# The shifted copies for the width-31 convolution: from sixteen on-chip transfers to one write to device memory and four reads

## Chip, cores and metric

One Trainium2 chip, 8 cores, each with its own sequence of the prompt batch (2048 tokens) and its own 16 of the 128 sample sequences (8 tokens each). All weights are read by every core. The cores exchange nothing. The metric is device time in microseconds of the slowest core.

## What is computed

Two layers. In each, x is normalised, projected by w_in (1024 to 2560 columns) and shared out to four mixers of 256 channels: a gated convolution of width 3 (A), pooling over windows of 2 to 16 (B), an HGRN2 recurrence (C), and a Conformer convolution module (D). The mixers' outputs go through w_out, and a SwiGLU block of hidden width 2816 follows. Only mixer D bears on the change:

```python
u = d_a * jax.nn.sigmoid(d_g)
yd, buf = causal_dwconv(u, s_conf[:, l], conf_dw[l])      # depthwise, width 31, 256 channels
yd = jax.nn.silu(layernorm(yd + conf_b[l], conf_ln_g[l], conf_ln_b[l]))
```

## The kernel before, in words

Channels lie on the 128 partitions, tokens along the rows. A layer is cut into 4 tiles (g = 0 to 7 over both layers) of 544 columns: 512 prompt tokens and 32 sample tokens. A tile passes through the mixer steps and then the feed-forward steps; the feed-forward steps of tile g - 1 are interleaved with the mixer steps of tile g on each engine, by the digits of PLACES, which say how many mixer steps go before each feed-forward step. Tile 0 has no feed-forward work beside it. Each engine runs its list in order, and semaphores (tallies with named counts) order the engines among each other.

The width-31 convolution of the prompt part runs on TensorE. A channel group c (128 channels, two of them) is cut into 4 blocks b of 32 channels. A matmul over 128 partitions handles 4 taps at once: partition 32 s + i of UDX[:, c, b] holds channel 32 b + i shifted by s columns, and DWX holds diagonal blocks of taps. Eight matmuls q, 4 columns apart, cover 32 taps:

```python
for q in range(8):
    for b in range(4):
        mm = pe.matmul(f[32 * b:32 * b + 32], DWX[:, (c * 4 + b) * 8 + q, :], UDX[:, c, b, 4 * q:4 * q + 512], q == 0, q == 7)
```

The steps in question, for each tile g and group c:

- dg, da (projections on TensorE; sigmoid on ScalarE, L101): VectorE's da multiplies both into UDp[:, c], 128 rows of 542 bf16 values (30 carried over and 512 new), and marks ("udp", g, c). UDp lies in the buffer FFR, and the profile names it so: UDX<-FFR is the copy, and "FFR<-pf,FFR 128x512 bf16" the product.
- spread_ud on SP's queue, for c = 0 and then c = 1: it waits for ("udp", g, c) and for the end of the last tile's convolution ("Dc", g - 1, c), and issues 16 DMAs that copy 32 rows each from UDp to UDX, one for each shift s and block b. All 16 count on udx_in[c].
- (cv, g, c) on TensorE waits for udx_in[c]. Between (cv, g, 0) and (cv, g, 1) stands (ca, g, 1), a small step of mixer C.
- Then ScalarE evicts with the bias (z), and layer norm follows (zb, ln1 to ln4).

SP's list goes in order, so what stands behind a wait of SP waits with it. For tile i: from i = 2 on, for each of 8 row blocks, the load of x for tile i and the store of tile i - 2; the load of the HGRN states; spread_ud for both groups; in tiles 3 and 7 the stores of mixer states and, in tile 3, the loads for the next layer; then the store of HGRN states, which waits for ("stf", i, 1). The weights come on GpSimd's queue, 256 KB at a time into a ring of 9 slots (WR): the first time in float32 from the inputs, with a bf16 copy stored to wb in device memory, later from wb. In the profile q0 is GpSimd's DMA queue and q1 is SP's.

Every DMA of the kernel is issued in Engine.dma (L131), every matmul in L95, every activation in L101, every product of two tensors on VectorE in L104; go by the tiles' names.

Of the kernel before, what the change touches and what calls it, by code (L numbers as in the profile page):

```python
# [7 lines left out]
BF16 = mybir.dt.bfloat16  # L8
AF = mybir.ActivationFunctionType
ALU = mybir.AluOpType  # L10
# [309 lines left out]
def build_program():  # L320
    nc = bass.Bass("TRN2", target_bir_lowering=False)
# [4 lines left out]
    def dout(name, shape):  # L326
        return nc.dram_tensor(name, shape, F32, kind="ExternalOutput").ap()
# [23 lines left out]
    conf_sT = dout("conf_sT", [128, 2, 2, 16, 30])  # L351
    hgrn_sT = dout("hgrn_sT", [128, 2, 16, 2, 64])
    x1_d = nc.dram_tensor("x1", [128, NTILE, 8, W], F32).ap()
    wb_d = nc.dram_tensor("wb", [2, 96, 128, 1024], BF16).ap()

    with ExitStack() as es:
# [18 lines left out]
        UDX = sb("UDX", [128, 2, 4, 540], BF16)  # L375
# [55 lines left out]
        UDp, off = carve(FFR, off, [2, 542], BF16)  # L431
# [19 lines left out]
        T1s, off = carve(MR, off, [4, 23], F32)  # L451
        T2s, off = carve(MR, off, [4, 23], F32)
# [16 lines left out]
        pe_done, act_done, dve_done = Tally("pe_done"), Tally("act_done"), Tally("dve_done")  # L469
        w_in_slot = [Tally("w_in_slot%d" % i, 16) for i in range(NSLOT)]  # L470
        cst_in, par_in, pw_in, id_in = [Tally(n_, 16) for n_ in ("cst_in", "par_in", "pw_in", "id_in")]
        x_in = [[Tally("x_in%d_%d" % (b_, k), 16) for k in range(8)] for b_ in range(2)]
        x_out = [Tally("x_out%d" % k, 16) for k in range(8)]
        sa_in, sb_in, sd_in = Tally("sa_in", 16), Tally("sb_in", 16), Tally("sd_in", 16)
        sh_in = [Tally("sh_in%d" % i, 16) for i in range(2)]
# [2 lines left out]
        csa_out, csb_out, csd_out = Tally("csa_out", 16), Tally("csb_out", 16), Tally("csd_out", 16)  # L478
        hp_out = Tally("hp_out", 16)
        wb_out = [Tally("wb_out%d" % i, 16) for i in range(NWB)]  # L480
        udx_in = [Tally("udx_in%d" % c, 16) for c in range(2)]
        outs = x_out + hs_out + [cpa_out, cpb_out, cpd_out, csa_out, csb_out, csd_out, hp_out]
        tallies = [pe_done, act_done, dve_done] + w_in_slot + [cst_in, par_in, pw_in, id_in, sa_in, sb_in, sd_in]
        tallies += [t for b_ in x_in for t in b_] + sh_in + udx_in + wb_out + outs
        mbank, fbank = Banks(PM), Banks(PF)

        def spare(g):
# [458 lines left out]
        def vector(dve):  # L946
# [91 lines left out]
            def pb(g, c):  # L1038
                t, pp, ps_ = g % NTILE, PBp[:, c], PBs[:, c]
                iw = CST[:, C_IW + c:C_IW + c + 1]  # L1040
                if c == 1:
                    dve.wait_ge(dve_done, ("t2", g, c))
                    dve.tt(T1[:, 7:527], T2[:, 7:527], T2[:, 3:523], ALU.add).then_inc(dve_done, ("t3", g, c))
                    dve.wait_ge(dve_done, ("t2s", g, c))
                    dve.tt(T1s[:, :, 7:23], T2s[:, :, 7:23], T2s[:, :, 3:19], ALU.add).then_inc(dve_done, ("t3s", g, c))
                    dve.wait_ge(dve_done, ("t3", g, c))
                    dve.tt(T2[:, 15:527], T1[:, 15:527], T1[:, 7:519], ALU.add).then_inc(dve_done)
                    dve.wait_ge(dve_done, ("t3s", g, c))
                    dve.tt(T2s[:, :, 15:23], T1s[:, :, 15:23], T1s[:, :, 7:15], ALU.add).then_inc(dve_done, ("t2s", g, c))
                dve.wait_ge(dve_done, ("t2s", g, c))  # L1050
                for lo, hi, Tw, Ts in ((0, 64, T1, T1s), (64, 128, T2, T2s)):
                    dve.stt(prompt(PL[lo:hi, c]), halves(Tw[lo:hi, 15:527]), iw[lo:hi], halves(pp[lo:hi, 15:527]), ALU.mult,
                            ALU.subtract).then_inc(dve_done)
                    dve.stt(PL[lo:hi, c, 256:288].rearrange("p (j t) -> p j t", t=8), Ts[lo:hi, :, 15:23], iw[lo:hi],
                            ps_[lo:hi, :, 15:23], ALU.mult, ALU.subtract).then_inc(dve_done)
                    if t == 0:
                        dve.tt(T16[lo:hi, :], Tw[lo:hi, 15:31], CST[lo:hi, C_RC + 16 * c:C_RC + 16 * c + 16], ALU.mult).then_inc(
                            dve_done, ("t16", g, c, lo))
                        dve.wait_ge(dve_done, ("t16", g, c, lo))
                        dve.tt(PL[lo:hi, c, 0:16], T16[lo:hi, :], pp[lo:hi, 15:31], ALU.subtract).then_inc(dve_done)  # L1060
                dve_done.mark(("pl", g, c))
                if g == NTILE:
                    dve.wait_ge(cpb_out, ("cpb", 0))
                dve.copy(CARB[:, c, :], pp[:, 512:527]).then_inc(dve_done)
                dve.copy(STGB[:, c, 4 * t:4 * t + 4], ps_[:, :, 8:23]).then_inc(dve_done, ("stgb", g, c), ("plend", g, c))
# [246 lines left out]
        def sync(sp):  # L1312
            def load_x(g, k):
                src = xT if g < NTILE else x1_d
                if g >= NTILE:
                    sp.wait_ge(x_out[k], ("x", g - NTILE))
                sp.dma(XB[g % 2][:, k], src[:, g % NTILE, k, :]).then_inc(x_in[g % 2][k], ("x", g))

            def store_x(g, k):
                dst = x1_d if g < NTILE else yT  # L1320
                sp.dma(dst[:, g % NTILE, k, :], FF[:, k]).then_inc(x_out[k], ("x", g))

            def spread_ud(g, c):
                sp.wait_ge(dve_done, ("udp", g, c))
                if g == 0:
                    sp.wait_ge(dve_done, "udx0")
                else:
                    sp.wait_ge(pe_done, ("Dc", g - 1, c))
                for s in range(4):
                    n = 540 if s < 3 else 539  # L1330
                    for b in range(4):
                        sp.dma(UDX[32 * s:32 * s + 32, c, b, 0:n], UDp[32 * b:32 * b + 32, c, s:s + n]).then_inc(udx_in[c], ("udx", g))

            def load_states(l):
                sp.dma(STGA[:], sconv[:, l]).then_inc(sa_in, ("sa", l))
                sp.dma(STGB[:], spool[:, l]).then_inc(sb_in, ("sb", l))
                sp.dma(STGD[:], sconf[:, l]).then_inc(sd_in, ("sd", l))

            sp.dma(PAR[:], par_d).then_inc(par_in, "par")
            for k in range(8):  # L1340
                load_x(0, k)
            sp.dma(CST[:], cst_d).then_inc(cst_in, "cst")
            load_states(0)
            sp.wait_ge(dve_done, ("H", 0, 7))
            for k in range(8):
                load_x(1, k)
            for i in range(2 * NTILE + 2):
                l, t = i // NTILE, i % NTILE
                if i >= 2:
                    for k in range(8):  # L1350
                        sp.wait_ge(dve_done, ("x4", i - 2, k))
                        if i < 2 * NTILE:
                            load_x(i, k)
                        store_x(i - 2, k)
                if i >= 2 * NTILE:
                    continue
                if i >= 2:
                    sp.wait_ge(hs_out[i % 2], ("hs", i - 2))
                sp.dma(STT[:, i % 2], shgrn[:, l, 4 * t:4 * t + 4]).then_inc(sh_in[i % 2], ("sh", i))
                for c in range(2):  # L1360
                    spread_ud(i, c)
                if t == NTILE - 1:
                    sp.wait_ge(dve_done, ("stga", i, 1))
                    sp.dma(conv_pT[:, l], CARA[:]).then_inc(cpa_out, ("cpa", l))
                    sp.dma(conv_sT[:, l], STGA[:]).then_inc(csa_out, ("csa", l))
                    sp.wait_ge(dve_done, ("stgb", i, 1))
                    sp.dma(pool_pT[:, l], CARB[:]).then_inc(cpb_out, ("cpb", l))
                    sp.dma(pool_sT[:, l], STGB[:]).then_inc(csb_out, ("csb", l))
                    sp.wait_ge(dve_done, ("stgd", i, 1))
                    sp.dma(conf_pT[:, l], UDT[:]).then_inc(cpd_out, ("cpd", l))  # L1370
                    sp.dma(conf_sT[:, l], STGD[:]).then_inc(csd_out, ("csd", l))
                    if l == 0:
                        sp.wait_ge(csa_out, ("csa", 0))
                        sp.wait_ge(csb_out, ("csb", 0))
                        sp.wait_ge(csd_out, ("csd", 0))
                        load_states(1)
                sp.wait_ge(dve_done, ("stf", i, 1))
                sp.dma(hgrn_sT[:, l, 4 * t:4 * t + 4], STT[:, i % 2]).then_inc(hs_out[i % 2], ("hs", i))
                if t == NTILE - 1:
                    sp.wait_ge(dve_done, ("se", i, 3))  # L1380
                    sp.dma(hgrn_pT[:, l], SS[:]).then_inc(hp_out, ("hp", l))
            for t in outs:
                t.mark("end")
                sp.wait_ge(t, "end")
# [153 lines left out]
```

## Time and profile before

| | |
|---|---|
| median of 3 runs | 1689.64 us (1687.6 to 1891.82) |
| profiled execution, its own time | 1688.21 us |
| its slowest core's span (core 1) | 1686.7 us; the eight cores 1682.4 to 1686.7 |
| granted TensorE clock, mean | 0.976 to 0.980 of full speed |
| busy in the span: TensorE, VectorE, ScalarE, GpSimd | 94%, 50%, 44%, 31% |
| DMA queues q0 (GpSimd), q1 (SP) | 59.2% and 9.8% of 16 engines' time |

The profile is of one execution on the slowest core, and times in it count from the start of its span. The 1.5 us between span and time lie outside the recorded instructions.

### The profile page before, as it was taken

Reading aid. Unit: us, or ns where it says so; the run is one execution under the profiler, and the core shown is the slowest. Engines: PE = TensorE matmul, PEld = TensorE weight load, DVE = VectorE, ACT = ScalarE, POOL = GpSimd, SP = SyncE. Lnnn points to the kernel's source line nnn. Section 1 sums busy time; section 2 is a strip of 40 time slices with the busy share of each in tenths; the row PEclk is TensorE's granted clock in tenths of the full one; section 3 lists DMA queues with packets and bytes.
Section 4 is the critical chain, followed back from the end, with each engine's and each line's share of the span. In section 5 each row is a group of like instructions: output and inputs, shape, how many; then the busy total and the mean of one; then the engine's idle time right before and its main releaser. Section 6 shows DMA issues by size and latency. Waiting matters only on the chain.

```text
span 1686.7 us, 37948 instructions; the slowest of 8 cores (1682.4 to 1686.7 us)
## 1 busy us (share of the span) xinstructions
PE 1582.3 (94%) x14064; PEld 1280.3 (76%) x14064; DVE 838.8 (50%) x1790; ACT 744.2 (44%) x1173; POOL 516.9 (31%) x966
## 2 busy tenths in 40 slices
PE   5756999999999999999999999999999999999995
PEld 3534877888878877888778888788877888788884
DVE  4745553435553565445653755535654455535212
ACT  2545356333555325543356435553255533564111
POOL 3401433323234333323423233122233422222220
PEclk9957999999999999999999999999999999999998
DMA  9923897876669867648956697676588975545542
GB/s 218 245 71 107 192 205 183 157 208 208 165 147 193 284 172 204 162 144 251 220 167 169 198 235 187 122 130 225 158 190 201 216 245 142 151 125 161 173 133 91
DMA packets 127060, 301.71 MB, mean 179 GB/s; under 512 B 23424, under 2 KB 36864, under 8 KB 126592
## 3 DMA queue, kind: packets, MB, share of 16 engines
q0 software_dynamic: 90688, 246.67, 59.2%
q1 hardware_dynamic: 36192, 52.60, 9.8%
q8 instruction: 117, 1.92, 0.5%
q14 instruction: 63, 0.52, 0.1%
HBM read 289.30 MB, written 70.97 MB: 214 GB/s over the span
## 4 chain that ended last, share of the span: by engine, by line
PE 83%; ACT 7%; DVE 5%; issue 3%; DMA 1%; SPq 1%; DVEq 0%; ACTq 0%
PE pf L95 53%; PE pm L95 30%; ACT L101 3%; SPq L131 1%; ACT RSTM L101 1%; DVE NTMP L112 1%; DMA XB<-xT 1%; ACT TMPF L101 1%; DVE H L112 1%; ACT MR L101 1%; ACT KTOK L101 1%; DVE FFR L104 1%; DVE MR L112 0%; ACT FFR L101 0%; DMA UDX<-FFR 0%
## 5 line engine op out<-in xcount | busy, mean ns | idle before, releaser
L95 PE MATMUL pf<-HF,WR 128*128 128x272 bf16 x5632 | 674.3, 280 | 7.6 <-ACT TMPF L101 6.9
L95 PEld LDWEIGHTS pf<-HF,WR 128*128 128x128 bf16 x5632 | 546.3, 98 | 116.8 <-issue 16.8
L131 POOL DMA_DIRECT2D WR<-wb x530 | 284.7, 539 | 750.4 <-PE pf L95 437.3
L95 PE MATMUL pf<-ACTB,WR 128*128 128x272 bf16 x2816 | 332.9, 279 | 0.0
L95 PEld LDWEIGHTS pf<-ACTB,WR 128*128 128x128 bf16 x2816 | 274.1, 98 | 51.7 <-issue 1.4
L95 PE MATMUL pm<-H,WR 128*128 128x272 bf16 x2240 | 275.1, 283 | 13.5 <-ACT FFR L101 3.9
L104 DVE TENSOR_TENSOR ACTB<-pf,TMPF 128x544 bf16<-128x544 f32 x176 | 127.4, 724 | 293.1 <-PE pf L95 222.2
L95 PEld LDWEIGHTS pm<-H,WR 128*128 128x128 bf16 x2240 | 218.0, 98 | 66.4 <-issue 25.0
L101 ACT ACTIVATE TMPF<-pf 128x544 f32<-128x544 f32 x176 | 109.6, 623 | 305.3 <-PE pf L95 283.3
L101 ACT ACT_TABLE_LOAD x116 | 148.8, 1283 | 66.4 <-PE pm L95 38.1
L101 ACT ACTIVATE MR<-pm 128x544 f32<-128x544 f32 (+4 forms) x184 | 94.6, 524 | 180.2 <-PE pm L95 180.0
L95 PE MATMUL pm<-MIX,WR 128*128 128x272 bf16 x1024 | 122.2, 282 | 2.5 <-ACT MR L101 1.8
L112 DVE SCALAR_TENSOR_TENSOR NTMP<-MR,PAR,RSTM 128x544 f32<-128x544 f32 x64 | 49.9, 780 | 140.3 <-ACT RSTM L101 140.3
L95 PEld LDWEIGHTS pm<-MIX,WR 128*128 128x128 bf16 x1024 | 100.2, 98 | 23.5 <-issue 4.4
L131 POOL DMA_DIRECT2D wb<-WR x174 | 96.6, 555 | 64.6 <-DMA WR<-w_in_u 35.5
L101 ACT ACTIVATE FFR<-pf 128x544 f32<-128x544 f32 x64 | 39.8, 622 | 136.1 <-PE pf L95 136.1
L101 ACT ACTIVATE SQM<-XB 128x544 bf16<-128x544 f32 x128 | 79.8, 652 | 36.1 <-DVE XB L104 24.8
L95 PE MATMUL pm<-SQM,ONEB 128*128 128x272 bf16 x448 | 66.0, 295 | 29.0 <-ACT SQM L101 28.4
L131 POOL DMA_DIRECT2D WR<-w_down_u x96 | 51.0, 535 | 130.3 <-PE pf L95 65.1
L95 PEld LDWEIGHTS pm<-SQM,ONEB 128*128 128x128 bf16 x448 | 42.6, 99 | 46.8 <-issue 39.3
L112 DVE SCALAR_TENSOR_TENSOR NTMP<-FFR,PAR,RSTF 128x544 f32<-128x544 f32 x64 | 49.8, 779 | 49.4 <-ACT RSTF L101 49.4
L112 DVE SCALAR_TENSOR_TENSOR HF<-XB,PAR,RSTM 128x544 bf16<-128x544 f32 x64 | 45.2, 781 | 51.2 <-ACT RSTM L101 51.2
(124 smaller groups left out, 1281.7 us busy)
## 6 DMA issues: line engine op xcount, KB each, us to landing
WR<-wb POOLq DMA_DIRECT2D x498, 256.0 KB, 3.8
wb<-WR POOLq DMA_DIRECT2D x158, 256.0 KB, 6.6
WR<-w_down_u POOLq DMA_DIRECT2D x64, 256.0 KB, 5.8
WR<-w_gate_u POOLq DMA_DIRECT2D x43, 256.0 KB, 6.0
WR<-w_up_u POOLq DMA_DIRECT2D x43, 256.0 KB, 6.3
WR<-w_in_u POOLq DMA_DIRECT2D x40, 256.0 KB, 9.2
XB<-xT SPq DMA_DIRECT2D x32, 272.0 KB, 9.7
x<-FFR SPq DMA_DIRECT2D x32, 272.0 KB, 9.1
```

Of the source, the lines that this page charges most:

```text
L95: return Ins(self.h and self.h.matmul(out, lhsT=lhsT, rhs=rhs, start=start, stop=stop))
L101: return Ins(self.h and self.h.activation(out=out, in_=in_, func=func, **kw))
L104: return Ins(self.h and self.h.tensor_tensor(out=out, in0=in0, in1=in1, op=op))
L112: return Ins(self.h and self.h.scalar_tensor_tensor(out=out, in0=in0, scalar=scalar, in1=in1, op0=op0, op1=op1))
L131: return Ins(self.h and self.h.dma_start(out=out, in_=in_))
```

## The change

For each tile and group, UDp[:, c] is written as it is, 128 rows of 542 values, to a new tensor ud in device memory; SP waits for that write to land; then four DMAs, one for each shift s, read it back. The read for shift s fills the 32 partitions 32 s to 32 s + 31 with all four blocks, so it moves 128 rows of 540 values (539 for s = 3) that start s values into the stored row. SP also waits, from tile 1 on, for the last tile's reads before it writes ud again. In VectorE's step pb a key of the tally has another name for the second group.

```diff
+    ud_d = nc.dram_tensor("ud", [2, 128, 542], BF16).ap()
...
+        ud_out = [Tally("ud_out%d" % c, 16) for c in range(2)]
...
-                    dve.tt(T2s[:, :, 15:23], T1s[:, :, 15:23], T1s[:, :, 7:15], ALU.add).then_inc(dve_done, ("t2s", g, c))
-                dve.wait_ge(dve_done, ("t2s", g, c))
+                    dve.tt(T2s[:, :, 15:23], T1s[:, :, 15:23], T1s[:, :, 7:15], ALU.add).then_inc(dve_done, ("t4s", g, c))
+                dve.wait_ge(dve_done, ("t4s" if c == 1 else "t2s", g, c))
...
                 else:
                     sp.wait_ge(pe_done, ("Dc", g - 1, c))
+                    sp.wait_ge(udx_in[c], ("udx", g - 1))
+                sp.dma(ud_d[c], UDp[:, c]).then_inc(ud_out[c], ("ud", g))
+                sp.wait_ge(ud_out[c], ("ud", g))
                 for s in range(4):
                     n = 540 if s < 3 else 539
-                    for b in range(4):
-                        sp.dma(UDX[32 * s:32 * s + 32, c, b, 0:n], UDp[32 * b:32 * b + 32, c, s:s + n]).then_inc(udx_in[c], ("udx", g))
+                    rows = bass.AP(tensor=ud_d.tensor, offset=ud_d.offset + c * 128 * 542 + s, ap=[[542, 32], [32 * 542, 4], [1, n]])
+                    sp.dma(UDX[32 * s:32 * s + 32, c, :, 0:n], rows).then_inc(udx_in[c], ("udx", g))
```

## Rows read from the trace of the kernel before

**Rows 1.** The page: its head and table 1 (busy us, share, instructions).

```profile
span 1686.7 us, 37948 instructions; the slowest of 8 cores (1682.4 to 1686.7 us)
...
PE 1582.3 (94%) x14064; PEld 1280.3 (76%) x14064; DVE 838.8 (50%) x1790; ACT 744.2 (44%) x1173; POOL 516.9 (31%) x966
```

**Rows 2.** The page: the chain that ended last, by engine.

```profile
PE 83%; ACT 7%; DVE 5%; issue 3%; DMA 1%; SPq 1%; DVEq 0%; ACTq 0%
```

**Rows 3.** What PE waited for: us in total, times, longest.

```profile
PE pm L95 <- DMA UDX<-FFR: 6.2, 1, 6.2
...
PE pm L95 <- DMA WR<-w_in_u: 1.2, 1, 1.2
```

**Rows 4.** Timeline of tile 0: start us, length us, engine, operation, count.

```profile
59.97 23.20 SPq L131 DMA_DIRECT2D UDX<-FFR  x32
...
67.79 0.78 DVE L104 TENSOR_TENSOR FFR<-pf,FFR 128x512 bf16<-128x512 f32 x2
...
79.04 1.91 PE L95 MATMUL pm<-UDX,DWX 128*32 128x512 bf16 x32 [1.08 <-ACT MR L101]
...
82.64 0.41 PE L95 MATMUL pm<-MR 64*64 64x64 bf16 x8 [0.20 <-DVE AT L104]
...
89.29 3.60 PE L95 MATMUL pm<-UDX,DWX 128*32 128x512 bf16 x32 [6.24 <-DMA UDX<-FFR]
```

**Rows 5.** Stretches: us, busy us of each engine, PEclk, DMA share, GB/s.

```profile
81.00:89.30 8.30, 1.21 (x23) 0.70 (x22) 1.75 (x8) 2.32 (x5) 2.70 (x5) 0.67 1.08 245
89.30:93.00 3.70, 3.59 (x32) 1.20 (x32) 0.00 (x0) 0.00 (x0) 0.00 (x0) 0.50 0.97 217
```

**Rows 6.** DMA from 59.9 to 63.8 us: packets of each queue.

```profile
DMA packets 350, 0.81 MB, mean 209 GB/s; under 512 B 45, under 2 KB 45, under 8 KB 350
...
q0 software_dynamic: 350, 0.81, 105.0%
```

**Rows 7.** DMA from 63.8 to 88.5 us: queues, issues (median landing).

```profile
q0 software_dynamic: 2196, 5.14, 90.9%
q1 hardware_dynamic: 1536, 1.11, 16.6%
...
UDX<-FFR SPq DMA_DIRECT2D x20, 33.8 KB, 5.9
```

**Rows 8.** DMA from 32 to 50 us, while x tiles are loaded.

```profile
q0 software_dynamic: 1021, 2.42, 59.7%
q1 hardware_dynamic: 1052, 2.04, 41.2%
```

**Rows 9.** DMA from 98 to 180 us, engines mostly idle: issues, landing.

```profile
STT<-shgrn SPq DMA_DIRECT2D x1, 256.0 KB, 3.4
...
hgrn_sT<-STT SPq DMA_DIRECT2D x1, 256.0 KB, 2.3
```

**Rows 10.** The x loads issued from 20 to 59 us.

```profile
L131 SPq DMA_DIRECT2D XB<-xT x8: 328/606/759, 27.3 to 31.5; - x8
...
DMA to landing us min/median/max: 8.4/15.3/21.7
```

**Rows 11.** Timeline of tile 1.

```profile
210.20 22.92 SPq L131 DMA_DIRECT2D UDX<-FFR  x32
...
240.09 1.91 PE L95 MATMUL pm<-UDX,DWX 128*32 128x512 bf16 x32 [0.43 <-ACT KTOK L101]
```

**Rows 12.** DMA from 210 to 234 us (tile 1), then 839 to 863 (tile 4).

```profile
q0 software_dynamic: 1390, 3.15, 64.8%
...
UDX<-FFR SPq DMA_DIRECT2D x24, 33.8 KB, 4.1
...
q0 software_dynamic: 1736, 4.87, 76.4%
```

**Rows 13.** The page: traffic of device memory.

```profile
HBM read 289.30 MB, written 70.97 MB: 214 GB/s over the span
```

**Rows 14.** All instructions that touch UDX: DMA landing.

```profile
DMA to landing us min/median/max: 1.9/4.2/7.2
```

More of the change, by code:

```diff
@@ L483, in build_program @@
         tallies = [pe_done, act_done, dve_done] + w_in_slot + [cst_in, par_in, pw_in, id_in, sa_in, sb_in, sd_in]
-        tallies += [t for b_ in x_in for t in b_] + sh_in + udx_in + wb_out + outs
+        tallies += [t for b_ in x_in for t in b_] + sh_in + ud_out + udx_in + wb_out + outs
         mbank, fbank = Banks(PM), Banks(PF)
```

## Prediction

> **What bounds the kernel now.** The first view to read is the head of the page: TensorE (PE) has matmuls in flight for 1582.3 of 1686.7 us [rows 1]. The second is the chain that ended last: it lies on PE for 83% of the span and on the DMA that fills UDX for about 0% of it [rows 2]. So a transfer can matter only where PE itself waits for it, and the third view, PE's own waits, says where that is: in one place in the whole execution, 6.2 us long [rows 3]. All else that the change touches is hidden work.
>
> The timeline of tile 0 shows that place [rows 4]. SP issues the 32 on-chip copies of both channel groups from 59.97 to 83.17 us, 0.73 us each. The first group's convolution (cv, 0) starts at 79.04 and has no such wait. The second group's product is ready at 67.79 + 0.78 = 68.57, its last copy is issued just before 83.17, and PE, done with the step before at 82.64 + 0.41 = 83.05, starts (cv, 1) at 89.29. Over these 8.3 us PE is busy 1.21 us; the granted clock falls to a mean of 0.67 and stands at 0.50, the 1.2 GHz level, while the convolution runs [rows 5]: its 32 matmuls take 3.60 us, those of (cv, 0) took 1.91. The wait thus costs 6.2 us and 1.7 us more behind it. ScalarE and PE do nothing else in between, so nothing that is already late hides there. 7.9 us, 0.5% of the time, is the most that the change can give.
>
> **The change, part by part.** Removed for each of the 16 pairs of tile and group: 16 issues on SP. Added: one write of 128 rows, a wait of SP for its landing, four reads of 128 rows. Rows moved grow from 512 to 640. Issue time is 5 x 0.73 = 3.6 in place of 11.6 us. The wait for the last tile's UDX that is added on SP costs nothing: PE waited for that semaphore before the convolution whose end SP waits for one line earlier. The renamed tally key in pb leaves the same numbers to be waited for. Both are costed at nothing, and there is nothing they could uncover.
>
> What decides is when the second group's last read lands. Two things set this: how long a DMA on SP's queue (q1) takes to start, and how fast its packets get through engines that also serve the weights (q0).
>
> The start, under load: SP's first copy is issued at 59.97, and until 63.8 all 350 packets on the engines are q0's [rows 6]: 3.9 us. From there to 88.5 q1 has 1536 packets and q0 2196, which hold 90.9% of the engines [rows 7]. A q0 packet takes 0.909 x 16 x 24.7 / 2196 = 0.164 us, a q1 packet (two data packets and a small one per copy and engine) 0.166 x 16 x 24.7 / 1536 = 0.043 us. From the last packet to PE's start are 89.29 - 88.5 = 0.8 us.
>
> The rate when q1 has a backlog, which this change makes: while the eight x tiles are loaded, from 32 to 50 us, q0 moves 1021 packets and q1 1052 [rows 8]. They take turns, one to one. (The Trainium skill, DMA: Bandwidth & Descriptors, Queues, rings and completion order, says that an engine goes round its queues packet by packet; by that rule the trace agrees, 1021 against 1052.) So a backlogged q1 packet costs 0.164 + 0.043 = 0.21 us. A DMA of 128 rows is 8 data packets and one small one for each of 16 engines: 9 x 0.21 = 1.9 us; four reads 7.6 us.
>
> Tile 0 with these numbers. First group: write issued 59.97, packets 63.9 to 65.8, landed 66.6. Reads issued from 66.6 to 69.5, packets from 70.5 to 78.1, landed 78.9; (cv, 0) wants them at 79.04 and hardly waits. Second group: product ready at 68.57, SP free at 69.5, write issued there. But q1's ring is served in order, and the first group's reads stand ahead of it till 78.1: written by 80.0, landed 80.8. That is the wait that takes the place of the issues: before, nothing of the second group had to land before its copies could start. Reads start 3.9 us later at 84.7, end 92.3, landed 93.1. (cv, 1) starts at 93.1 in place of 89.3: 3.8 us later. The clock is at its low level either way, so the convolution still takes 3.60. If (cv, 0) came 1 us late, that would vanish in the same wait, as PE is idle from 83.05.
>
> What the trace of before doesn't show is a DMA of this size from or to device memory, on q1, under this load. Bounds: with idle engines a store of 256 KB landed in 2.3 us and a load in 3.4 [rows 9]. Then the second group is there at 68.6 + 2.3 + four issues of 0.73 + 3.4 = 77.2, before PE asks at 83.05, and all 7.9 us are won. At the other end stand the x loads, the same kind of DMA with twice the bytes and both queues full: the quickest landed after 8.4 us and the slowest after 21.7, which I take for the first and the last, issued 4.2 us later [rows 10], so (4.2 + 21.7 - 8.4) / 7 = 2.5 us for each further one. That gives the first group at 59.97 + 8.4 + 8.4 + 3 x 2.5 = 84.3, the second group's write at 86.8 and its reads at 86.8 + 8.4 + 7.5 = 102.7; but q0's burst is over by about 93, so I end this at 98, 8.7 us late. I take 3.8, since the load in this stretch is that of rows 7 and the packets are of half the size of x's.
>
> Tiles 1 to 7: the order repeats. In tile 1, SP starts at 210.20 and (cv, 1) at 240.09, 29.9 us later, after a wait on ScalarE alone [rows 11]; the other six have the same order. On the timetable of tile 0 the second group lands 93.1 - 60.0 = 33.1 us after the start, 3.2 too late. But q0 holds only 64.8% of the engines in tile 1 and at most 76.4% (tile 4), and a copy lands in 4.1 us there against 5.9 in tile 0 [rows 12, 7]. With a start of 3.9 - 1.8 = 2.1 us and 0.65 x 0.164 + 0.043 = 0.15 us a packet (9 in 1.3 us, 36 in 5.4 us): first write landed at 4.2, its reads' packets end at 11.7, second write landed at 13.8, reads landed at 13.8 + 2.1 + 5.4 + 0.8 = 22.1. 7.8 us are to spare, more than the 3.5 of before (last copy issued at 22.3, 4.1 to landing). Bounds per tile: 0 to 3.2 us. q0 comes in bursts, which can fill the second half of a tile's stretch; I take 1 us for all seven tiles, and 7 x 3.2 = 22 as the upper bound.
>
> Behind SP's new waits stand, on SP: the other group's DMAs (counted above), in tiles 3 and 7 the state stores (SP comes to them a little earlier than now), then the hgrn store and the x loads, which both wait for work far later in the tile. None has a waiter that near. On POOL's queue nothing moves, but q1's burst takes turns with the weights: 10 DMAs x 1.9 = 19 us of a tile's packets that came more evenly before; two writes in it, 3.8 us, are new. PE's waits for weights come to 1.2 us in all [rows 3], so I add nothing; if that cover were gone, one late weight tile would be a wait of the size of one DMA, 2 us. Device memory: 128 rows x 1084 B x 16 = 2.2 MB written and 8.8 MB read, 11 on top of 289.30 + 70.97 MB [rows 13], 3%; costed at nothing for the same reason.
>
> Sum: 3.8 + 1.0 = +4.8 us on the profiled execution's own 1688.2 us (span 1686.7 and 1.5 around it), which lies 1.4 below the median of 1689.6: 1693.0 us. A measurement of this kernel can tell about 2% (34 us) from no change.
>
> **Rivals.** First, coalescing wins. For it: copies of 34 KB took 23 us to issue for 1.1 MB. Against it: a second start of 3.9 us and the ring order. If the load hurts less than in rows 7, so that the second group is there at 77 to 88 us, the gain is 1.3 to 7.9: 1680 to 1687. The Trainium skill (DMA: Bandwidth & Descriptors, Anatomy of one DMA) has about 2.0 us plus bytes over 436 GB/s for each DMA, most of it the receipt of the write, and its Rules for kernel authors advise merging transfers under 64 KB: by that the second group would be there at about 76 us and the full gain made. Row 7's 5.9 us for 34 KB disagrees while the weights stream. Chance 0.28.
>
> Second, the steady tiles begin to wait: device memory is slow under this traffic on q1. It decides where the second group lands more than 29.9 us after SP's start. On the tile 0 timetable all seven pay 3.2: 1688.2 + 3.8 + 22 = 1714. Chance 0.12 for 1699 to 1722. On the timetable of the x loads (rows 10) the second group lands 42.7 us after the start, 12.8 late in each tile and then a convolution at the low clock (1.7 more): 1688.2 + 8.7 + 7 x 14.5 = 1798, slower by 6%. Against it: q1's landings between 1.9 and 7.2 us over the whole execution, 4.2 in the middle [rows 14]. Chance of more than 1722: 0.05.
>
> Third, the change does nothing that shows: in tile 0 the serial write and the faster issue cancel within 1 us and no other tile waits: 1687 to 1691, around 1689. Chance 0.15.
>
> **How the numbers follow.** The forecast's own case (tile 0 later by 1 to 9 us, other tiles 0 to 2) has 0.40 and spans 1690 to 1699. Leaving out its rivals' outer ends, the range is 1681 to 1709. Faster by over 2% would need 34 us where at most 7.9 are there: 0.01. Slower by over 2%: 0.05. Within: 0.94.
>
> **What would show it.** In the profile after: (cv, 1) of tile 0 starting near 93 us with PE waiting for UDX some 10 us; the second group's write landing near 81 though issued near 69.5; no wait of PE for UDX in tiles 1 to 7; SP's issues down from 256 to 80. Wrong: (cv, 1) at 83 us with a clock that stays up; reads with larger packets than the rows of 1080 B (then the turns with q0 cost less and the first rival wins); waits for UDX in steady tiles; or a PE that waits for weights where q1 bursts.

## Result and profile after

Measured: 1720.3 us, median of 4 runs (1716.9 to 1729.9), against 1689.6 of before. The ratio is 1.019, 95% interval 1.0148 to 1.0233: some 31 us slower, clear of noise, outside the stated range (1681 to 1709) and far from the predicted 1693. Of the rivals it is the second, the steady tiles that begin to wait, at a price near its lower figure (1714). In some executions the cores of one half of the chip ran at a lower granted clock, as in the 1891.82 us in the table of before; the ratios leave such executions out.

The page of the slowest core after, core 2, its head and chain (compare [rows 1, 2]; the slowest core of before was core 1):

```profile
span 1718.5 us, 37802 instructions; the slowest of 8 cores (1696.9 to 1718.5 us)
...
PE 1590.4 (93%) x14064; PEld 1282.5 (75%) x14064; DVE 838.8 (49%) x1790; ACT 744.9 (43%) x1173; POOL 516.2 (30%) x966
...
PE 75%; DMA 11%; ACT 5%; DVE 4%; issue 3%; SPq 1%; DVEq 0%; POOL 0%; ACTq 0%; POOLq 0%
PE pf L95 49%; PE pm L95 25%; DMA ud<-FFR 5%; DMA UDX<-ud 4%; DMA WR<-w_in_u 3%; ACT L101 2%; SPq L131 1%; DVE NTMP L112 1%; ACT RSTM L101 1%; ACT TMPF L101 1%; DVE FFR L104 1%; ACT MR L101 0%; DMA XB<-xT 0%; ACT KTOK L101 0%; DVE XB L104 0%
```

Five per cent of the chain is the write to ud and four the reads of it; before, UDX's copies were on it for about none. What PE waited for, on core 2 after, then on the same core before (us in total, times, longest):

```profile
PE pm L95 <- DMA UDX<-ud: 29.8, 6, 10.6
...
PE pm L95 <- DMA WR<-w_in_u: 5.1, 4, 2.4
...
PE pf L95 <- DMA WR<-w_in_u: 3.5, 2, 1.8
```

```profile
PE pm L95 <- DMA UDX<-FFR: 5.0, 2, 3.7
...
PE pm L95 <- DMA WR<-w_in_u: 2.5, 1, 2.5
```

The core's span grew from 1685.4 to 1718.5, by 33.1 us. Waits for UDX account for 24.8, waits for weights for 8.6 - 2.5 = 6.1, and PE's busy time rose by 6.0 (1584.4 to 1590.4) because the convolution after a wait runs at the 1.2 GHz level; smaller waits that shrank make up the other 4 us. The other cores waited for UDX 14.4 to 27.7 us, in three to five places.

Tile 0 after, the answer to [rows 4]:

```profile
59.60 0.33 SPq L131 DMA_DIRECT2D ud<-FFR  x1
...
68.16 2.58 SPq L131 DMA_DIRECT2D UDX<-ud  x4
...
70.84 0.91 SPq L131 DMA_DIRECT2D ud<-FFR  x1
...
84.57 3.60 PE L95 MATMUL pm<-UDX,DWX 128*32 128x512 bf16 x32 [3.59 <-DMA UDX<-ud]
...
86.67 2.12 SPq L131 DMA_DIRECT2D UDX<-ud  x4
...
101.25 3.29 PE L95 MATMUL pm<-UDX,DWX 128*32 128x512 bf16 x32 [10.62 <-DMA UDX<-ud]
```

The first group's write lands at 68.1, 8.5 us after its issue. The second group's is issued at 70.84 and SP gets past it at 86.67, after 15.8 us. Its reads go out at once and land at 101.1. PE waits twice, and both convolutions run at the low clock. Tile 1 (the answer to [rows 11]) and the waits of tiles 5 and 6:

```profile
221.55 0.32 SPq L131 DMA_DIRECT2D ud<-FFR  x1
...
228.91 2.24 SPq L131 DMA_DIRECT2D UDX<-ud  x4
...
231.35 0.34 SPq L131 DMA_DIRECT2D ud<-FFR  x1
...
239.22 4.75 SPq L131 DMA_DIRECT2D UDX<-ud  x4
...
256.16 3.61 PE L95 MATMUL pm<-UDX,DWX 128*32 128x512 bf16 x32 [5.21 <-DMA UDX<-ud]
```

```profile
1086.85 3.38 PE L95 MATMUL pm<-UDX,DWX 128*32 128x512 bf16 x32 [1.87 <-DMA UDX<-ud]
```

```profile
1295.85 3.32 PE L95 MATMUL pm<-UDX,DWX 128*32 128x512 bf16 x32 [6.11 <-DMA UDX<-ud]
```

In tile 1, 34.5 us pass from SP's first issue to the landing, where 29.9 are there; in tile 6 it is 35.5. Tiles 2, 4 and 7 have no such wait on this core, tile 3 one of 2.4 us.

The engines' queues while the first group's reads and the second group's write pass in tile 0 (72 to 84 us), and in tile 1 while the second group's reads are out (239 to 256 us); columns packets, MB, share of 16 engines, as in [rows 7]:

```profile
q0 software_dynamic: 773, 1.81, 76.9%
q1 hardware_dynamic: 703, 0.68, 24.6%
```

```profile
q0 software_dynamic: 1053, 2.32, 73.7%
q1 hardware_dynamic: 576, 0.55, 15.0%
```

In tile 0 a q1 packet now takes 0.246 x 16 x 12 / 703 = 0.067 us and a q0 packet 0.769 x 16 x 12 / 773 = 0.191, so one turn of both is 0.26 us, where the prediction had 0.21 from [rows 7]. In tile 1 q0 holds 73.7% of the time over the 17 us in which the 576 packets of the second group's reads get through. The turns are not one to one there: from 242.5 to 255.5 us, when all but two of these packets move, q0 has 932 packets and q1 574. Why q0 gets more than its turn is not shown.

### The profile page after: what moved, and what is told of

The parts are those of the page before. It is cut to its first block, busy times and chain, and to the rows that moved or that the text cites. A ratio compares the mean times of both kernels' runs of the same rounds, so it can differ in the third digit from the quotient of the medians.

```text
span 1718.5 us, 37802 instructions; the slowest of 8 cores (1696.9 to 1718.5 us)
## 1 busy us (share of the span) xinstructions
PE 1590.4 (93%) x14064; PEld 1282.5 (75%) x14064; DVE 838.8 (49%) x1790; ACT 744.9 (43%) x1173; POOL 516.2 (30%) x966
## 4 chain that ended last, share of the span: by engine, by line
PE 75%; DMA 11%; ACT 5%; DVE 4%; issue 3%; SPq 1%; DVEq 0%; POOL 0%; ACTq 0%; POOLq 0%
PE pf L95 49%; PE pm L95 25%; DMA ud<-FFR 5%; DMA UDX<-ud 4%; DMA WR<-w_in_u 3%; ACT L101 2%; SPq L131 1%; DVE NTMP L112 1%; ACT RSTM L101 1%; ACT TMPF L101 1%; DVE FFR L104 1%; ACT MR L101 0%; DMA XB<-xT 0%; ACT KTOK L101 0%; DVE XB L104 0%
## 5 line engine op out<-in xcount | busy, mean ns | idle before, releaser
L101 ACT ACTIVATE SQM<-XB 128x544 bf16<-128x544 f32 x128 | 80.1, 652 | 35.4 <-DVE XB L104 24.8
```

What stands on the lines that cost most here:

```text
L101: return Ins(self.h and self.h.activation(out=out, in_=in_, func=func, **kw))
```

## Experiments

Ratios are to runs of the kernel before on the same chip, with 95% intervals; its median was 1688.3 to 1689.0 there. The rival causes: (A) the write that must land first, the order in q1's rings and the turns with q0; (B) reads from device memory slow in themselves; (B2) the extra traffic; (C) full engines, whatever the ring; (D) for tile 0, the engines rather than SP's issue.

**e1, the reads without the write.**

```diff
-                sp.dma(ud_d[c], UDp[:, c]).then_inc(ud_out[c], ("ud", g))
-                sp.wait_ge(ud_out[c], ("ud", g))
...
+            for c in range(2):
+                sp.dma(ud_d[c], UDX[:, c].rearrange("p b n -> p (b n)")[:, 0:542]).then_inc(ud_out[c], ("ud", 0))
```

> The four reads of each group stay, but from a ud that is written once at the start with zeros: no write and no wait of SP in the tiles (so the prompt part of mixer D convolves zeros). Theory A (the serial write and the ring order cost the time; the reads by themselves are no worse than the copies): in tile 0 the second group's reads are issued at about 70 us and have landed by 84 to 88, at or before the 89 of before; no wait for UDX in tiles 1 to 7; 1682 to 1690 us. Rival B (reads from device memory are slow in themselves beside the weights): the wait of tile 0 stays over 5 us and some of tiles 1, 5, 6 still wait; 1698 us or more.

Measured 1691.4 us, 1.0009 [0.9992, 1.0026]. PE never waits for UDX, on any core. So the reads fit, even in the busy tiles; rival B is out. But the time is 1 us above A's band, and the gain that theory A gave in tile 0 isn't there either: on the slowest core

```profile
PE pm L95 <- DMA WR<-w_in_u: 7.8, 3, 3.1
...
PE pf L95 <- DMA WR<-w_in_u: 0.7, 3, 0.3
```

PE waits 8.5 us for weights, and comes to the first convolution at 87.7 in place of 79.0 (83.8 to 87.7 on the eight cores, where it was 76.6 to 80.2). The likely reading is that the reads' burst takes from the weights what it wins for UDX.

**e2, the write without its wait, beside the on-chip copies.**

```diff
+                if g > 0:
+                    sp.wait_ge(ud_out[c], ("ud", g - 1))
+                sp.dma(ud_d[c], UDp[:, c]).then_inc(ud_out[c], ("ud", g))
                 for s in range(4):
                     n = 540 if s < 3 else 539
                     for b in range(4):
                         sp.dma(UDX[32 * s:32 * s + 32, c, b, 0:n], UDp[32 * b:32 * b + 32, c, s:s + n]).then_inc(udx_in[c], ("udx", g))
```

> The kernel before with its sixteen on-chip copies, and the write to ud ahead of them that nobody waits for. Theory A: the write's packets cost only their turns, some 2 us in the ring ahead of the copies: 1688 to 1694 us. Rival B2 (it is the extra traffic to device memory that holds up q0 and q1): waits of PE for weights and UDX grow by several us in the steady tiles; 1700 us or more.

Measured 1692.1 us, 1.0016 [1.0001, 1.0031]. The write's traffic costs some 3 us (0.2 to 5.2 by the interval), within the band of A. Neither half of the change costs more than that alone, so the rest of the 31 us comes with the wait between them.

**e3, both writes ahead of the reads.**

```diff
+            def write_ud(g, c):
+                sp.wait_ge(dve_done, ("udp", g, c))
+                if g > 0:
+                    sp.wait_ge(udx_in[c], ("udx", g - 1))
+                sp.dma(ud_d[c], UDp[:, c]).then_inc(ud_out[c], ("ud", g))
...
+                for c in range(2):
+                    write_ud(i, c)
                 for c in range(2):
                     spread_ud(i, c)
```

spread_ud keeps the wait for the write and the four reads.

> The kernel after with one thing changed: SP issues both groups' writes, and only then the reads of the first and of the second group. Theory A (ring order): the second group's write lands some 8 us after its issue, as the first does (in the kernel after it took 15.8 us in tile 0 behind the first group's reads); in tile 0 (cv, 1) starts near 95 in place of 101 us, steady tiles wait 0 to 2 us in all; 1700 to 1708 us. If the ring order is not what makes the second write late, the time stays at 1715 to 1722.

Measured 1697.8 us, 1.0050 [1.0033, 1.0067], 2 us better than the expected band: this reordering takes back 22 of the 31 us. Tile 0 on its slowest core (core 3), and how long its DMAs took to land (median, us):

```profile
59.33 8.91 SPq L131 DMA_DIRECT2D ud<-FFR  x2
...
68.33 11.43 SPq L131 DMA_DIRECT2D UDX<-ud  x8
...
85.25 3.60 PE L95 MATMUL pm<-UDX,DWX 128*32 128x512 bf16 x32 [6.26 <-DMA UDX<-ud]
...
95.36 3.60 PE L95 MATMUL pm<-UDX,DWX 128*32 128x512 bf16 x32 [4.40 <-DMA UDX<-ud]
```

```profile
ud<-FFR SPq DMA_DIRECT2D x1, 135.5 KB, 8.2
```

The row of SP that begins at 59.33 holds both writes, the second issued some 8.6 us after the first. The first lands after 8.2 us (above), the second after 8.8 and not after 15.8 (the second row here, of DMAs issued from 60 to 100 us):

```profile
UDX<-ud SPq DMA_DIRECT2D x6, 135.0 KB, 12.1
...
ud<-FFR SPq DMA_DIRECT2D x1, 135.5 KB, 8.8
```

**e4, wide rows.** ud is stored by partition, four blocks side by side, and a read takes one run of 4330 bytes for each of 32 partitions (UDX has rows of 542 for it); the write is four DMAs.

```diff
-                sp.dma(ud_d[c], UDp[:, c]).then_inc(ud_out[c], ("ud", g))
+                for b in range(4):
+                    by_block = bass.AP(tensor=ud_d.tensor, offset=ud_d.offset + c * 128 * 542 + b * 542, ap=[[4 * 542, 32], [1, 542]])
+                    sp.dma(by_block, UDp[32 * b:32 * b + 32, c]).then_inc(ud_out[c], ("ud", g))
...
+                    rows = bass.AP(tensor=ud_d.tensor, offset=ud_d.offset + c * 128 * 542 + s, ap=[[4 * 542, 32], [1, 4 * 542 - s]])
```

> The kernel after with ud stored as 32 rows of four blocks, so that a read is 32 rows of 4330 bytes in place of 128 rows of 1080 (the write is four DMAs of 32 rows for that). Theory A (turns by packets with q0): a read has 3 packets for each engine in place of 9, four reads 12 turns of about 0.3 us, 4 us in place of some 9; first group landed some 5 us sooner, second group 10 us sooner; in tile 0 (cv, 1) at 88 to 92 us, no waits in steady tiles; 1688 to 1697 us. Rival B (bytes from device memory or the start of each DMA set the pace): within 4 us of the kernel after, 1714 to 1722 us.

Measured 1694.5 us, 1.0029 [1.0011, 1.0047]. The same bytes in a quarter of the read rows take back 26 of the 31 us. In tile 0 (slowest core, 4) the second convolution starts at 92.1, where it was 101.3. Steady tiles were expected not to wait, but on this core PE still waits 3.0 us in tile 1. The queue of SP from 64 to 92 us there:

```profile
q1 hardware_dynamic: 667, 1.31, 18.7%
```

That is 1.31 MB in 0.187 x 16 x 28 = 84 us of the engines' time, 16 KB per us; in the kernel after (72 to 84 us, above) it was 0.68 MB in 47 us, 14 KB per us. The bytes take about as long as before, so they are not the price. What went with the short rows is q0's turns between them.

**e5, writes first and wide rows together.** The edit is that of e3 and that of e4.

> Writes first and wide rows together. Measured so far: writes first alone 1697.8, wide rows alone 1694.5 us, before 1688.3. Theory A (ring order and turns by packets are two shares of the same delay, behind the serial write): no waits in steady tiles, in tile 0 (cv, 1) at 84 to 88 us; 1686 to 1692 us. If the two removed the same microseconds, the time stays at 1693 to 1696.

Measured 1688.6 us, 0.9997 [0.9987, 1.0007]: the time of the kernel before. The two overlap (22 and 26 of 31). Not all waits are gone: on the slowest core (7) PE waits for UDX 6.4 us, all of it in tile 0, where (cv, 1) starts at 89.2 and not at 84 to 88; three cores have no such wait at all.

**e6, the write and its wait ahead of the sixteen copies.**

```diff
                 sp.dma(ud_d[c], UDp[:, c]).then_inc(ud_out[c], ("ud", g))
                 sp.wait_ge(ud_out[c], ("ud", g))
...
-                    sp.dma(UDX[32 * s:32 * s + 32, c, :, 0:n], rows).then_inc(udx_in[c], ("udx", g))
+                    for b in range(4):
+                        sp.dma(UDX[32 * s:32 * s + 32, c, b, 0:n], UDp[32 * b:32 * b + 32, c, s:s + n]).then_inc(udx_in[c], ("udx", g))
```

> The write and SP's wait for it stay as in the kernel after, and the sixteen on-chip copies of before follow in place of the four reads. Theory A: the write and its wait (8 us for the first group, some 7 for the second) and twice 11.6 us of issue stand in one line on SP, so the second group lands 8 + 12 + 7 + 12 + 4 = 43 us after the start where 29.9 are there: 13 us late in each of seven tiles and 17 in tile 0, and convolutions at the low clock: 1770 to 1810 us. Rival (SP's wait is cheap, and it is the reads behind each other in the ring that cost): within 1700 to 1730 us.

Measured 1763.0 us, 1.044 [1.0421, 1.0458] (two executions), some 7 us under the expected band and far from the rival's. PE waits for UDX 67 us on the slowest core. With the wait in SP's line the issue time of sixteen copies, harmless before, costs 43 us more than that of four reads: the merging in the change is real, and its wait eats more than it gives.

**e7, the second group's write on ScalarE's queue.**

```diff
             def p1c(g, p):
+                if p == 0:
+                    act.wait_ge(dve_done, ("udp", g, 1))
+                    if g > 0:
+                        act.wait_ge(udx_in[1], ("udx", g - 1))
+                    act.dma(ud_d[1], UDp[:, 1]).then_inc(ud_out[1], ("ud", g))
...
-                sp.dma(ud_d[c], UDp[:, c]).then_inc(ud_out[c], ("ud", g))
+                if c == 0:
+                    sp.dma(ud_d[c], UDp[:, c]).then_inc(ud_out[c], ("ud", g))
```

> The kernel after, with the second group's write issued by ScalarE on its own queue (at its first step after that product) and waited for by SP as before. Theory A (the ring's order): this write no longer stands behind the first group's four reads, lands in some 9 us in place of 15.8, and the time comes near that of writes first: 1694 to 1702 us. Rival C (the second write is late because the engines are full, whatever its ring): it still lands after 14 us or more, 1712 to 1722 us.

Measured 1707.7 us, 1.0112 [1.0096, 1.0127]: between the bands, 6 us above A's. The write of tile 0's second group in the kernel after, and here, from issue to landing:

```profile
ud<-FFR SPq DMA_DIRECT2D x1, 135.5 KB, 15.8
```

```profile
ud<-FFR ACTq DMA_DIRECT2D x1, 135.5 KB, 9.6
```

15.8 against 9.6 us, in the same stretch, on engines as full: it was the ring's order and not the load alone, so C falls as the main cause. The rest up to e3's time stays in tiles 1 and 6: on the slowest core (6) PE waits 6.6 and 5.8 us for UDX there, and in e3 (core 3) 0 and 1.9. On its own ring the write takes turns with the first group's reads, while in e3 it is ahead of them; in tile 1 SP has issued the last read 21.6 us after its first issue here (213.99 to 235.56) and 16.5 us in e3 (215.92 to 232.38).

**e8, twelve copies, no device memory.** The kernel before, with the four copies that stay on their own partitions (s = b) made by VectorE in da2.

```diff
+                pe.wait_ge(dve_done, ("udxv", g, c))
...
-                    for b in range(4):
+                    for b in [b for b in range(4) if b != s]:
                         sp.dma(UDX[32 * s:32 * s + 32, c, b, 0:n], UDp[32 * b:32 * b + 32, c, s:s + n]).then_inc(udx_in[c], ("udx", g))
...
                 dve.copy(CARD[:, c, :], UDp[:, c, 512:542]).then_inc(dve_done)
+                if g > 0:
+                    dve.wait_ge(pe_done, ("Dc", g - 1, c))
+                for s in range(4):
+                    n, r = 540 if s < 3 else 539, slice(32 * s, 32 * s + 32)
+                    dve.copy(UDX[r, c, s, 0:n], UDp[r, c, s:s + n]).then_inc(dve_done, *([("udxv", g, c)] if s == 3 else []))
```

> The kernel before; of the sixteen copies the four whose rows stay on their own 32 partitions (s = b) are made by VectorE, ahead of the convolution, and SP issues twelve. Theory A (in the kernel before the wait of tile 0 is SP's issue time): SP's last copy of tile 0 goes out some 5.8 us sooner, PE's wait of 2 to 6 us there is gone or under 1 us, and some of the 1.7 us of the low clock; 1681 to 1686 us against 1688.3 of before. Rival D (tile 0 is bound by the DMA engines, which are full with weights there): the time moves by under 2 us, as with the reads-only kernel, whose wait for UDX was gone and whose time was not shorter.

Measured 1684.2 us, 0.9975 [0.9965, 0.9985], faster than both kernels. SP's row of tile 0 and the copies of VectorE:

```profile
59.09 17.05 SPq L131 DMA_DIRECT2D UDX<-FFR  x24
```

```profile
L122 DVE COPY UDX<-FFR x64: 273/293/440, 73.3 to 1448.3; 32x540 bf16<-32x540 bf16 x48, 32x539 bf16<-32x539 bf16 x16
```

SP is done 17.05 us after its first issue (23.20 in [rows 4]), no core waits for UDX any more, and the 64 small copies of 0.29 us lie on an engine that is half idle. Rival D falls as it was stated, and the account by SP's issue time holds. The edit also takes a quarter of the copies' packets off the engines, and no run separates the two. In e1 the same waits were gone without a gain, with 36 packets per group and engine as here, but dearer ones and in a burst; that this is why weights came late there was not tried by itself.

**e9 and e10, the change in some tiles only.** The others keep their sixteen copies. TILES stands for (2, 3, 4, 7) in e9 and for (0,) in e10.

```diff
+                if g in TILES:
                     sp.dma(ud_d[c], UDp[:, c]).then_inc(ud_out[c], ("ud", g))
                     sp.wait_ge(ud_out[c], ("ud", g))
```

> The change in tiles 2, 3, 4 and 7 alone, where PE hardly waited for UDX in the kernel after; tiles 0, 1, 5 and 6 as before. Theory A (the time is lost where q0's burst of weights falls on the second group's reads, and nowhere else): 1687 to 1692 us against 1688 to 1690 of before. Rival (the traffic itself costs, spread over all tiles): half of the 31 us, 1700 us or more.

Measured 1688.7 us, 0.9996 [0.9985, 1.0006].

> The change in tile 0 alone, tiles 1 to 7 as before. It prices tile 0: from the trace after, the second convolution there starts some 12 to 14 us later than before (101 against 87 to 89), so 1700 to 1704 us, and the rest of the 31 us belongs to tiles 1, 5 and 6. By the prediction's timetable it would be 1692 to 1694.

Measured 1699.8 us, 1.0072 [1.0053, 1.0091]. In four quiet tiles the change costs nothing; tile 0 alone costs 11 to 12 us. The rest of the 31, some 19 us, is left to tiles 1, 5 and 6, by subtraction and by the waits in the trace after; they were not run alone. On the slowest core of e10 (core 1) tile 0 looks as in the kernel after:

```profile
83.85 3.61 PE L95 MATMUL pm<-UDX,DWX 128*32 128x512 bf16 x32 [5.47 <-DMA UDX<-ud]
...
99.67 3.61 PE L95 MATMUL pm<-UDX,DWX 128*32 128x512 bf16 x32 [10.00 <-DMA UDX<-ud]
```

## Why the prediction was wrong

- **What bounds the kernel, and where the wait was: right.** PE's one wait for UDX in tile 0 came with SP's sixteen issues per group; e8, with twelve, has no such wait and gains 4.8 us of the 7.9 that were the most.
- **The mechanism in tile 0: right; its size a third.** Both new waits came as described, the second group's write behind the first group's reads, and PE waiting some 10 us for (cv, 1): 10.6. (cv, 0), which should hardly wait, waited 3.6. The term that was mis-sized is the landing of the second group: 93.1 predicted, 101.1 measured. It comes from three places. The first write took 8.5 us in place of 6.6: its packets began after 1.9 us and not 3.9, but took longer, and 2.1 us passed between the last data and the landing, where I had 0.8 from the small on-chip copies. The second group's write was through at 86.7 in place of 80.8: 1.5 us of that come from the first write, 2.9 from the 45 turns (36 of the reads, 9 of the write), which took from 72.1 to 84.5 us and not 9.5 us, and 1.3 again from the landing. A turn cost 0.26 us and more, not 0.21: a q1 packet took 0.067 us in place of the 0.043 of the on-chip copies, and q0's 0.191 in place of 0.164. The second reads took 14.4 in place of 12.3. Tile 0 costs 11 to 12 us (e10), where the sum had 3.8.
- **Tiles 1 to 7: the step that failed.** "q0 holds only 64.8% of the engines in tile 1" is a mean over 24 us from SP's first issue, and I used it for every DMA in the line. The second group's reads come last: 34.5 us from first issue to landing in tile 1, not 22.1, and more than the 33.1 that I had as the upper bound. Of the 12.4 us between, 8.6 lie in these reads (16.9 us, not 8.3) and 3.2 in the first write (7.4, not 4.2). I named q0's bursts and gave them 1 us for all tiles; tiles 1, 5 and 6 together cost some 19. The quiet tiles hold to the estimate (e9: nothing). The trace of before had the answer in the stretch in which the last reads must pass, 20 to 30 us after SP's first issue. On its slowest core, q0 in that stretch in tiles 1, 4, 5 and 6 (230 to 240, 859 to 869, 1053.5 to 1063.5 and 1255 to 1265 us):

```profile
q0 software_dynamic: 869, 1.94, 93.8%
...
q0 software_dynamic: 485, 1.59, 56.3%
...
q0 software_dynamic: 918, 1.66, 90.9%
...
q0 software_dynamic: 923, 2.07, 95.9%
```

In tiles 2, 3 and 7 it was 61, 66 and 51%. So the three tiles in which most cores waited are the three with over 90%, while the mean over 24 us, the view of [rows 12], put the quiet tile 4 highest of tiles 1 to 7 (76.4%) and tile 1 near tile 2 (64.8 and 60.5%). No run moves the weights away from these reads, so the burst as the cause rests on this agreement, on e9 and on what e3 and e4 took back.

- **Costed at nothing: not nothing.** PE's waits for weights rose by 6.1 us on the slowest core. I had a cover of 1.2 us of waits and inferred that weights come early. In e1, with q1's bursts and no write, PE waits 8.5 us for weights on the slowest core; that the bursts push them late is the likely reading, not tried by itself.
- **The clock.** I let the low level change nothing, as the one convolution concerned had it already. With waits before other convolutions, PE's busy time rose by 6.0 us.
- **Traffic: small, but not nothing. Added waits of SP: right.** I had the traffic at nothing; the writes' alone costs some 3 us (e2). The wait for the last tile's reads and the tally's new name are in every kernel from e3 to e7, e5 with the time of before among them.
- **The rivals.** The second happened. I gave it 0.12 for 1699 to 1722 and set its price by tile 0's timetable. The first had 0.28. For it spoke the Trainium skill's advice to merge transfers under 64 KB (DMA: Bandwidth & Descriptors, Rules for kernel authors). Merging does pay here, 43 us between e6 and the kernel after, but only what the bounce, the way through device memory, had cost first. By the 2.0 us plus bytes over 436 GB/s of the Trainium skill that I cited (Anatomy of one DMA), which the page gives for DMAs that GpSimd issues, a write of 136 KB would land in 2.3 us by my estimate; the trace differs, as this one took 8.5. Another rule of the Trainium skill in the same table (Overlap DMA with compute) is to issue early and wait late. The change does the opposite, as SP's wait comes right behind the issue, and the trace agrees: the wait for the second write held SP for 15.8 us.

## What to carry to other kernels

Count a bounce through device memory as a chain of two landings on the queue, and price each with the load on the engines at its own time, not with a mean over the stage; in a kernel whose weights stream in bursts, the last link can meet one. Where two such chains share a queue, issue both writes before either's reads, and make the rows long, as a backlogged queue takes turns with the others packet by packet (1021 to 1052 in [rows 8]): each of the two took back over 20 of 31 us here. If issue time on one queue is the trouble, look first for the transfers that need no DMA at all: four of sixteen did not, and leaving them out was the only version that won.

## What the runs showed of the hardware

With the engines full, a write of 136 KB on SP's queue landed in 8.2 to 8.8 us with no reads of its queue ahead of it (tile 0 of the kernel after and of e3) and in 15.8 us behind four reads of its own queue. Half of the 8.5 us is not data. Of the first write after, issued at 59.60, no packet moved until 61.5; 107 and 32 of its 144 packets (eight rows and a small one for each of 16 engines) went from 61.5 to 64 and from 64 to 66 us, and it landed at 68.1:

```profile
q0 software_dynamic: 189, 0.46, 86.8%
q1 hardware_dynamic: 107, 0.11, 12.8%
```

```profile
q0 software_dynamic: 113, 0.25, 102.4%
q1 hardware_dynamic: 32, 0.03, 8.0%
```

With these 139 all its bytes were through; the five small packets that were left went by 67.4. So 2.1 us lie between the last data and the landing. The Trainium skill (DMA: Bandwidth & Descriptors, Anatomy of one DMA) puts most of a fixed cost of about 2.0 us there, in the receipt of the write, for DMAs that GpSimd issues. The trace agrees with that size for this write of SP's, but does not show the receipt itself.

At the start, the reads issued from 68.2 us had not one packet through by 72, and all packets were q0's:

```profile
DMA packets 322, 0.74 MB, mean 195 GB/s; under 512 B 43, under 2 KB 43, under 8 KB 322
...
q0 software_dynamic: 322, 0.74, 104.0%
```

But full engines are not the whole reason. In tile 1 the reads issued from 239.2 us had none through by 242.5 either, and there q0 held the engines for about a third of the time:

```profile
q0 software_dynamic: 57, 0.09, 36.1%
```

What sets these starts of 2 to 4 us is open.
